# A hybrid decoder layer on 8 cores: six input transposes by DMA, weights of v's second half issued sooner, bias addition ahead of the norm

### What is the reference?

```python
h = rms_norm(x, norm_pre)
proj = h @ w_in                                   # [u | v | g_sg | x_lru | g_lru]
u, v, g_sg, x_lru, g_lru = jnp.split(proj, ...)
z = rms_norm(v per head of 256, sg_norm)
y_sg = u * (chunk_spatial_mix(z, w_s, b_s)) * silu(g_sg)
xc = causal_conv(x_lru, conv_buf, conv_w, conv_b)
y_lru = rg_lru(xc, h0, ...) * silu(g_lru)
g_a, g_b = sigmoid(h @ w_merge + b_merge)
merged = g_a * (y_sg @ w_branch_sg) + g_b * (y_lru @ w_branch_lru)
x = x + rms_norm(merged @ w_out, norm_post)
x = x + sigmoid(x @ w_ple_gate + b_ple_gate) * (p @ w_ple)
```

### What does the change do?

`TD = 11`: tiles 0 to 10 are transposed as before. Tiles 11 to 16 are transposed by a DMA on SyncE's queue from the normalised tile straight into `hT`; `norm_x` and its square run one step further ahead for these, `xn` has four buffers in place of three. Chunks 4 to 7 are issued in steps 1 to 3 in place of 3 to 6, and x's tiles 9 to 12 each wait for one of them. The small loads move behind the last tile of x, and the masks and setups that read them to later steps. `copy_hT(1)` moves ahead of `ms_x(2)`. In the output stage `gate_bias(t)` moves ahead of the norm of tile t + 3.

```diff
+TD = 11
 ...
-        if j < NT:
+        if j < TD:
             take(("T", j), [6 + j % 2])
 ...
-        def xn(t): return halves(ylru, 16384 + (t % 3) * 2048, 1024)
+        def xn(t): return halves(ylru, 16384 + (t % 4) * 2048, 1024) if t % 4 < 3 else halves(mg, 31232, 1024)
 ...
         def wait_hT(te, t):
+            if t >= TD:
+                te.wait_ge(d_hT[t % 4], 16 * ((t - TD) // 4 + 1))
+                return
 ...
             for j in range(3, NSTEP):
-                if j < NT:
+                if j < TD:
                     transposes(j)
 ...
-                if j + 2 < NT:
+                if j < TD - 2:
                     square_x(j + 2)
-                if j < NT and j % 2 == 0:
+                if j == TD - 3:
+                    square_x(TD)
+                if TD - 2 <= j < NT - 3:
+                    square_x(j + 3)
+                if j < TD and j % 2 == 0:
                     copy_hT(j)
 ...
-                if t >= 3:
-                    ve.wait_ge(pe_T, t - 2)
+                if t >= TD + 4:
+                    ve.wait_ge(d_hT[t % 4], 16 * ((t - 4 - TD) // 4 + 1))
+                elif t >= 4:
+                    ve.wait_ge(pe_T, t - 3)
 ...
             for j in range(NSTEP + 2):
-                if j < NT and j % 2:
+                if 1 < j < TD and j % 2:
                     copy_hT(j)
                 if j < NT + 2:
                     of_step(j - 1, 1, ms_v)
-                if j + 1 < NT:
+                if j < TD - 1:
                     norm_x(j + 1)
-                if j + 2 < NT:
+                if j == 0:
+                    copy_hT(1)
+                if j < TD - 2:
                     ms_x(j + 2)
+                if j == TD - 2:
+                    ms_x(TD)
+                if TD - 2 <= j < NT - 2:
+                    norm_x(j + 2)
+                if TD - 2 <= j < NT - 3:
+                    ms_x(j + 3)
 ...
-                if j == 11:
+                if j == 13:
                     setup()
-                if j == 13:
+                if j == 17:
                     split_rows()
-                if j == 14:
+                if j == 18:
                     setup_rows()
 ...
             for t in range(NT):
+                if t < NB:
+                    gate_bias(t)
                 if t + 3 < NT:
                     ms_o(t + 3)
                     out_norm(t + 3)
-                if t < NB:
-                    gate_bias(t)
-                if t + 3 < NT:
                     residual(t + 3)
 ...
             for j in range(NSTEP + 1):
-                if 3 <= j < 7:
-                    refill(1 + j)
+                if j == 1:
+                    refill(4)
+                if 1 <= j < 4:
+                    refill(4 + j)
 ...
-                if j + 2 < NT:
-                    t = j + 2
+                for t in [j + 2] * (j < TD - 2) + [TD] * (j == TD - 2) + [j + 3] * (TD - 2 <= j < NT - 3):
                     rstd(pool_rsx, t + 1, dve_msx, sx(t) + 1, sx(t) + 2, 1, rows(t))
 ...
-                if j == 9:
+                if j == 11:
                     masks()
 ...
             def load_x(t):
                 if t >= NX:
                     sp.wait_ge(dve_xn, t - NX + 1)
+                if 9 <= t < 13:
+                    sp.wait_ge(d_r[t - 5], 16)
 ...
             for t in range(5, NT):
                 load_x(t)
-                if t == 10:
-                    sp.dma_start(out=sgw_f, ...)
-                    ...
+            sp.dma_start(out=sgw_f, ...)
+            ...
+            for t in range(TD, NT):
+                sp.wait_ge(dve_xn, t + 1)
+                sp.dma_start(out=hT[:, :, t * 128:t * 128 + rows(t)], in_=xn(t)[0:rows(t), :], transpose=True).then_inc(d_hT[t % 4], 16)
```

More of the change, by code:

```diff
@@ L190, in build_nc @@
         d_o = sem("d_o")
+        d_hT = [sem(f"d_hT{i}") for i in range(4)]
         d_wab = sem("d_wab")
@@ L1353, in sync_engine @@
                 load_x(t)
-                if t == 10:
[L1355 to L1358, removed]
+            sp.dma_start(out=sgw_f, in_=sgw.rearrange("p (h t) -> p h t", h=4)).then_inc(d_small, 16)
+            sp.dma_start(out=sgws_f, in_=sgws.rearrange("p (h t) -> p h t", h=2)).then_inc(d_small, 16)
+            sp.dma_start(out=sconvT, in_=sconv).then_inc(d_small, 16)
+            sp.dma_start(out=h0T[:].rearrange("p c q -> p (c q)"), in_=slru).then_inc(d_small, 16)
+            for t in range(TD, NT):
+                sp.wait_ge(dve_xn, t + 1)
+                sp.dma_start(out=hT[:, :, t * 128:t * 128 + rows(t)], in_=xn(t)[0:rows(t), :], transpose=True).then_inc(d_hT[t % 4], 16)
             sp.wait_ge(dve_nv, NV)
```

### What did one profiled run look like?

How to read it: one execution, slowest core, us unless ns; L and a number is a source line. 1 busy time by engine, 2 the same in 40 slices (tenths; PEclk the granted TensorE clock), 3 DMA queues, 4 the chain that set the end, 5 groups by cost and what they waited for, 6 DMA issues and landing times.

```text
span 716.3 us, 10241 instructions; the slowest of 8 cores (710.2 to 716.3 us)
## 1 busy us (share of the span) xinstructions
PE 692.8 (97%) x3846; PEld 328.0 (46%) x3846; DVE 468.5 (65%) x614; ACT 341.2 (48%) x520; POOL 96.7 (13%) x164
## 2 busy tenths in 40 slices
PE   7869999999999999999999999999999999999987
PEld 3434444444444544444444444444444444444433
DVE  2849776698898989889983412403314167887875
ACT  3848444857768685776864012021121124444331
POOL 2539540010101001010111000100010000000000
PEclk9989999999999999999999999999999999999998
DMA  8963144321303032130336411221132575756633
GB/s 180 290 173 66 25 68 66 59 32 28 60 0 59 1 60 29 31 60 0 59 51 146 87 30 30 49 40 30 30 49 40 106 183 134 209 147 178 186 106 111
DMA packets 38842, 58.98 MB, mean 82 GB/s; under 512 B 20165, under 2 KB 20805, under 8 KB 38410
## 3 DMA queue, kind: packets, MB, share of 16 engines
q0 software_dynamic: 12240, 25.20, 21.9%
q1 hardware_dynamic: 26400, 33.05, 15.4%
q10 hardware_dynamic: 154, 0.07, 0.1%
HBM read 69.47 MB, written 9.72 MB: 111 GB/s over the span
## 4 chain that ended last, share of the span: by engine, by line
PE 90%; DVE 4%; DMA 4%; issue 1%; ACT 1%; POOL 0%; DVEq 0%; POOLq 0%; ACTq 0%; SPq 0%
PE psA L454 62%; PE psA L671 8%; PE psA L629 8%; PE psA L441 4%; DMA ring<-wst 3%; PE psA L462 2%; PE psA L483 2%; PE psA L693 2%; DVE ylru L944 1%; PE psA L473 1%; DVE zy L973 1%; DMA ylru<-xin 1%; PE psA L427 0%; ACT S L724 0%; DVE ylru L1216 0%
## 5 line engine op out<-in xcount | busy, mean ns | idle before, releaser
L454 PE MATMUL psA<-hT,ring 128*128 128x512 bf16 x1536 | 338.1, 379 | 0.0
L454 PEld LDWEIGHTS psA<-hT,ring 128*128 128x128 bf16 x1536 | 148.4, 98 | 174.7 <-issue 0.4
L1264 POOL DMA_DIRECT2D ring<-wst x80 | 43.6, 554 | 394.7 <-PE psA L494 213.8
L1134 DVE SCALAR_TENSOR_TENSOR S<-S,psA 128x1024 f32<-128x1024 f32 x16 | 19.4, 1220 | 110.1 <-PE psA L454 110.1
L1049 DVE SCALAR_TENSOR_TENSOR mg<-mg,pv 128x1024 f32<-128x1024 f32 x48 | 61.6, 1284 | 20.4 <-ACT mg L771 19.5
L848 ACT ACTIVATE S<-psA,hb 128x1024 f32<-128x1024 f32 x16 | 17.8, 1115 | 118.3 <-PE psA L454 116.9
L441 PE MATMUL psA<-ring,hT 128*128 128x512 bf16 (+1 forms) x272 | 61.6, 387 | 9.1 <-DMA ring<-wst 5.7
L1268 POOL TENSOR_TENSOR smalls<-smalls,nhalf 128x1 f32<-128x1 f32 (+1 forms) x67 | 47.3, 712 | 168.3 <-DVE smalls L1180 121.5
L671 PE MATMUL psA<-hT,zy 128*128 128x512 bf16 x256 | 59.6, 386 | 0.0
L629 PE MATMUL psA<-ring,mg 128*128 128x512 bf16 x256 | 57.7, 379 | 0.1
L454 PE MATMUL psA<-zy,ring 128*128 128x512 bf16 x256 | 56.6, 379 | 0.0
(11 more groups left out here) (152 smaller groups left out, 813.1 us busy)
## 6 DMA issues: line engine op xcount, KB each, us to landing
ring<-wst POOLq DMA_DIRECT2D x80, 256.0 KB, 5.6
hT<-xin SPq DMA_DIRECT2D x16, 512.0 KB, 4.5
yout<-ylru SPq DMA_DIRECT2D x16, 512.0 KB, 3.2
ylru<-xin SPq DMA_DIRECT2D x10, 512.0 KB, 9.3
mg<-xin SPq DMA_DIRECT2D x6, 512.0 KB, 10.5
hT<-wpg POOLq DMA_DIRECT2D x2, 1024.0 KB, 16.2
S<-pin POOLq DMA_DIRECT2D x1, 1056.0 KB, 10.6
wab<-wabx POOLq DMA_DIRECT2D x1, 512.0 KB, 5.2
```

The costliest lines, as they stand in the source:

```text
L454: m = mm(psA[:, BANKS[key][h], :], lhsT=ring[:, i % NRING, k, :], rhs=src[:, k, c0:c0 + 512], start=(k == 0), stop=(k == KC - 1))
L1134: stt(out=ta(v), in0=ta(v), scalar=1.0, in1=pair(("bA", v)), op0=ALU.add, op1=ALU.mult)._wait_ge(pe_bA, v + 1).then_inc(dve_t1, 1)
L1264: ge.dma_start(out=ring[:, i % NRING].rearrange("p k n -> p (k n)"), in_=wst[i]).then_inc(d_o if i >= O0 else d_r[i % NRING], 16)
```

### How fast was the old version?

| | |
|---|---|
| measured, median of 3 (lowest to highest) | 718.06 us (717.5 to 718.11) |
| the profiled execution: time, span of the slowest core | 717.4 us, 716.3 us |
| PE busy | 692.8 us (97%) |
| DVE, ACT, POOL busy | 468.5, 341.2, 96.7 us |
| chain that ended last | PE 90%, DVE 4%, DMA 4%, issue 1%, ACT 1% |
| DMA transposes of the output stage | 18, median 3.1 us from issue to landing |

### Did it help?

New time over old: 0.9852, so faster.

The changed kernel takes 707.89 us (median of 4; 706.42 to 709.21) against 718.09 us (717.5 to 720.22): ratio 0.9852, 95% interval 0.9824 to 0.9880. The profiled execution took 709.21 us, its slowest core 708.2 us.

The account below looks back on a forecast made before the run. The prediction took TensorE to set the time, busy for 97% of the span. Its terms, 7.4 + 2.6 + 1.5 + 3 = 14.5 us, less 1 us for VectorE, gave 704.5 us, range 700.5 to 711.

Parts of the forecast that it names:

- the transposes: Projection of v: six transposes leave TensorE, 0.45 us each from one start to the next, about 2.6 us saved.
- The weights' wait: Before v's second half: the 5.42 us wait for weights vanishes, with about 2 us of low-clock matmuls behind it; 7.4 us.
- about 18.5 tiles of x: Loads of the first 50 us: roughly 18.5 tiles of x and 8 chunks, about 1.65 us of the shared engines each.
- The waits for the norm: Ahead of the six transposes: TensorE's waits for the norm go, the longest 1.08 us, about 1.5 us together.
- The tail: Output stage's end: the 3.15 us wait on the bias addition and slow matmuls behind it shrink, some 3 us saved.
- VectorE as the new pace: VectorE, full between 60 and 80 us, then paces some steps itself; 1 us taken off the gain.

### Why the prediction held, and which term was wrong

The prediction was 704.5 us with a range of 700.5 to 711; measured were 707.89 us. Direction and range were right, but of the 14.5 us that the terms added up to only 10.2 us came, and one term, the transposes, was wrong as a mechanism.

**Main cause.** The gain is the end of one wait: v's second half no longer stands for 3.5 to 5.4 us before its weights, with its first eight matmuls behind it taking 2.5 to 3.6 us in place of 1.9, since the granted clock had fallen (0.50, that is 1.2 of 2.4 GHz, over 44 to 48 us on the core read). With only the loads put in another order (the weights sooner, x's later tiles held back, the small loads behind x, and the masks and setups that read them later), the kernel took 712.2 us, 0.9904 of the time before: 6.9 us. The bias addition, moved alone, gave 716.44 us, 0.9973: 1.9 us. The change without any DMA transpose took 707.87 us, as the whole change did (707.89 us).

**The weights' wait, forecast at 7.4 us: right in its mechanism, somewhat high.** The step was that the DMA engines have time for the nine tiles and eight chunks that are needed by step 8, since what made the chunks late was x loaded ahead of need. The 7.4 us were read on the slowest core; over the eight cores the wait and the excess of the first eight matmuls behind it add up to 4.1 to 7.1 us, and the 6.9 us that the new order gave hold about 1 us of waits for the norm besides. With the chunks issued at their old steps but the rest of the new order kept, the kernel took 710.86 us and the wait was at most 2.1 us: most of it came from the order on SyncE's queue, the rest from the time of issue. One thing was overlooked: what the prediction counted as about 18.5 tiles of x are 16.5 tiles and 0.66 MB of small loads, which stood among them. These moved in every run that held x back, so the share of each is not shown.

**The transposes, forecast at 2.6 us for TensorE's time: wrong, next to nothing of it came.** The step "the six transposes go" counted what leaves TensorE and not what their replacement waits for. Put into the kernel before by themselves they gave 719.76 us (1.0022 of before). From the second half's start to the next stage it is 47.6 us with only the loads reordered and all transposes on TensorE, and 47.1 us with the whole change (medians of the cores): of 2.6 us 0.5 is left. New waits took the rest. A small one, 0.4 to 0.7 us on seven cores, is for VectorE's normalised heads. A second one is for the transposes themselves, 0.3 to 2.0 us on a core: they share the DMA engines with GpSimd's loads and land in 3.5 to 7.4 us in the median of a core, though transposes of the same size took 3.1 us in the output stage. With those loads moved behind them they landed in 3.0 to 3.1 us again and the wait was gone; the moved loads then came late themselves on six cores, and less that wait the stretch took 46.1 us. So, as an estimate from these rows, about 1.5 us of the 2.6 us could be had if nothing else needed the DMA engines there. The Trainium skill, page "DMA: Bandwidth & Descriptors", section "Issuing engines are not separate DMA queues", says that DMAs of all issuing engines run on the same 16 engines and interleave; these landing times agree. The third new wait is for ScalarE. The square of x that runs one step further ahead stands, once, as a second square in front of the copy of tile 8, and its tile of x, one of those held back, has only just been loaded. ScalarE's timeline on core 7 of the changed kernel, and then TensorE's, the transposes of tile 8 and the product that waited for the copy:

```profile
39.62 1.06 ACT L729 ACTIVATE S<-ylru 128x1024 bf16<-128x1024 f32 x1 [0.42 <-DMA ylru<-xin]
...
41.61 1.06 ACT L729 ACTIVATE S<-mg 128x1024 bf16<-128x1024 f32 x1 [0.84 <-DMA mg<-xin]
...
42.67 1.00 ACT L735 ACTIVATE hT<-psA 128x1024 bf16<-128x1024 bf16 x1
```

```profile
37.68 0.61 PE L432 MATMUL psA<-ident,ylru 128*128 128x128 bf16 x8
...
43.81 3.61 PE L446 MATMUL psA<-ring,hT 128*128 128x512 bf16 x16 [1.63 <-ACT hT L735]
```

The transpose of tile 8 had been done for over 4 us when ScalarE came to its copy, which cost TensorE 1.63 us here and 0.3 us or more on seven of the eight cores. The runs show that it takes both the deeper run ahead and the held-back x: with the transposes moved but x loaded as before no core had this wait at the copy of tile 8, and with x held back but no deeper run ahead one core of the sixteen of two such kernels had it, 0.61 us.

**The waits for the norm, forecast at 1.5 us: not a gain of the transposes.** They fell from 1.1 to 1.6 us to 0.3 us on every core (from 42 us on) with the new order of loads alone, which also puts VectorE's setups in later steps; so that microsecond was part of the 6.9 us already, and I had counted it beside the weights' wait, as the transposes' work. Whether the order or the later setups closed them was not tried apart.

**The tail, forecast at 3 us: right where the clock had fallen, less than half of it where it had not.** The step was that the wait of 3.15 us and the slow matmuls behind it come from the last tile's norm being ahead of the bias addition. With the bias addition moved alone the kernel gained 1.9 us. VectorE does come to it sooner, but it first ends the outputs of the tile before, so 0.94 us of wait stay, and a new one of 0.51 us stands before the embedding product that follows. The slow matmuls depended on the core: before, the wait was 3.15 us on all eight, but behind it the first eight matmuls took 2.7 to 3.3 us on three cores and 1.89 us on five. The profiles give the price of both cases. From the last tile's folded sums to a core's end it was 21.9 us on those five cores and 23.4 to 23.7 us on the three, and it is 20.3 to 20.6 us on every core of all five kernels with the bias addition moved, which take 0.3 us longer up to there: some 1.2 us less at the full clock, and about 2.8 us less where it had fallen.

**VectorE as the new pace, 1 us taken off:** in the same direction as what came, but VectorE was not the reason; on the slowest core it stood in TensorE's way for 0.7 us after the second half's start, the DMA for 2.0 us and ScalarE for 1.4 us.

**What stays open.** The order of loads and the bias addition, each alone, multiply to 0.9877; with the copy of tile 1 moved as well it is 0.9843, measured on another chip. The intervals nearly touch, and the tail accounts for part of the difference: with the order of loads alone it took 23.2 to 24.7 us on all eight cores, so that the bias addition had more slow matmuls to take away there than in the kernel before. Why the clock fell behind the same wait on some cores and not on others is not shown, and whether the copy of tile 1 is worth anything was not tried by itself.

### What carries over to other kernels?

When weights arrive late while the DMA engines are full, look first at what was loaded ahead of need: ordering the loads by the step that uses them gave most of this gain. Work taken off a full engine is worth only what its replacement doesn't make that engine wait for, so before moving transposes to DMA, add up the other transfers of that stretch and see what running further ahead puts in front of a copy in some engine's list. And a wait of a few microseconds on TensorE should be priced with the slow matmuls behind it, as a range where they show on some cores only.

### What did the hardware show unexpectedly?

A DMA transpose was dear here for the bytes it moved. In the run with the other loads out of its way, over 48 to 66 us on core 0, the queue held only transposes:

```profile
q1 hardware_dynamic: 4878, 1.21, 34.8%
```

That is 1.21 MB in 34.8% of 18 us, or 0.19 MB per microsecond of all engines, in packets of about 250 bytes. The plain loads of SyncE's queue in the kernel before, nearly all of them x, moved 9.31 MB in 61.9% of 50 us, 0.30 MB per microsecond, in packets of about 3 KB. The Trainium skill, page "Advanced Engine Details and Errata", section "X-Bar Transpose (TRN2)", says that "TRN2 transpose DMAs are as fast as regular DMAs"; by these rows a byte cost about 1.6 times as much engine time, and the measurement decides here. The two rows differ also in the size of their packets and in their source (on-chip buffers against main memory), and no run separates these from the transposing.
